# Up product ahead of the seven gate products, and all low parts of weights on POOL

## The edit

In a unit the up product now comes ahead of the seven gate products, on TensorE and in the ring. POOL makes the low parts of the weight sums too, so that its order is the ring's, and DVE's `lo_sum` is gone. The scaling of the up tiles on DVE stays near the up product, except in the last unit, where it waits until POOL is done with `w_a21`, because these tiles lie on the same memory. The gating of all four tiles comes at the end of the unit. In the last unit the high and low parts of tiles 0 to 3 are made between the last steps, and those of the others after the last gate product. Some overlaid buffers are laid out anew.

```diff
-RING_A11, RING_S2, RING_A12, RING_S1, RING_S3, RING_S4, RING_A22 = range(PARTS)
+UPS = 4
+RING_A11, RING_S2, RING_A12, RING_S1, RING_S3, RING_S4, RING_A22 = range(UPS, UPS + PARTS)
...
 # sync: loads of a unit
                     j = 1 + 2 * unit
+                    for n in (j, j + 1):
+                        for a, b in G8:
+                            load(u_[:, bass.ds(l * KD + a, b - a), n * PAIR:(n + 1) * PAIR], (b - a, PAIR))
                     if unit:
-                        sp.wait_ge(sum_lo, ((2 * l + f) * UNITS + unit) * 4)
-                        sp.wait_ge(lo_made, lows[0] - 4)
+                        sp.wait_ge(lo_made, lows[0] - UPS)
...
 # gpsimd
                 for unit in range(UNITS):
-                    base = ring[0]
+                    plain(UPS)
                     lo(w_a11[:, :])
-                    ring[0] = base + RING_A12
+                    lo(w_s2[:, :])
                     lo(w_a12)
-                    ring[0] = base + RING_A22
+                    lo(w_s1[:, :])
+                    lo(w_a21[:, :])
+                    lo(w_s2[:, :])
                     lo(w_a22[:, :])
-                    plain(4)
...
 # scalar, after the SiLU of the first two tiles
                 sums = C.now(sum_made)
-                rounded_held(0, w_a11[:, :])
-                rounded_sum(sums, 2, w_s2[:, :])
-                rounded_held(3, w_a12)
+                ring(AHEAD)
...
 # scalar, in a unit
+                    ring()
...
+                    rounded_held(0, w_a11[:, :])
+                    rounded_sum(sums, 2, w_s2[:, :])
+                    rounded_held(3, w_a12)
                     rounded_sum(sums, 1, w_s1[:, :])
...
+                    if last:
+                        ring()
+                        act_high(2)
+                        silu(slice(0, 2), slice(HALF, S))
+                        act_high(2)
+                        silu(slice(2, 4), slice(0, HALF))
+                    else:
+                        silu(slice(0, 2), slice(HALF, S))
+                        ring()
+                        silu(slice(2, 4), slice(0, HALF))
...
+                act_high(2)
                 act.wait_ge(product, C.now(product))
-                act_high(6)
-                ring()
-                act_high(6)
-                ring()
-                act_high(8)
-                ring()
-                act_high(2)
+                act_high(KF - 6)
...
 # vector, in a unit
-                    lo_sum(base + RING_S1, w_s1[:, :])
+                    if not last:
+                        for m in range(2):
+                            up_scaled(t + m, UP_BANKS[0][m])
+                    if not last:
+                        for m in range(2):
+                            up_scaled(t + 2 + m, UP_BANKS[1][m])
+                    dve.wait_ge(lo_made, SLOTS + base + RING_S2 + 1)
...
-                    lo_sum(base + RING_S3, w_a21[:, :])
...
+                    if last:
+                        dve.wait_ge(lo_made, SLOTS + base + RING_S3 + 1)
+                        for m in range(4):
+                            up_scaled(t + m, UP_BANKS[m // 2][m % 2])
...
-                    lo_sum(base + RING_S4, w_s2[:, :])
...
                     scaled(first, right)
+                    if last:
+                        act_low(0, 2)
...
                     scaled(second, left)
+                    if last:
+                        act_low(2, 4)
+                    for m in range(4):
+                        up_gated(t + m, m, C.next(silu_made, 4) - 1 if m == 0 else C.now(silu_made))
...
-                act_low(18, KF)
+                act_low(4, KF)
...
 # tensor
                 for unit in range(UNITS):
-                    strassen()
                     for banks in UP_BANKS:
                         pair(G8, KD, banks, h_hi, h_lo, for_dve, False)
+                    strassen()
```

More of the change, by code:

```diff
@@ L96 @@
 XR_CHUNKS = (KR // 2) * len(G8) + 1
-UNIT_CHUNKS = PARTS + 4
+UNIT_CHUNKS = UPS + PARTS
 FFN_CHUNKS = 4 + UNITS * UNIT_CHUNKS + (KD // 2) * len(G22)
@@ L227, in trunk @@
         u4 = u4[:, :]
-        w_a22, t_hi, t_lo, w_s1, w_s2 = views(("w_a22", [P, CW], F32), ("t_hi", [P, 4, 4, HALF], F32R),
-                                              ("t_lo", [P, 4, 4, HALF], F32R), ("w_s1", [P, CW], F32),
-                                              ("w_s2", [P, CW], F32))
+        w_a22, w_s1, w_s2, t_hi, t_lo = views(("w_a22", [P, CW], F32), ("w_s1", [P, CW], F32), ("w_s2", [P, CW], F32),
+                                              ("t_hi", [P, 4, 4, HALF], F32R), ("t_lo", [P, 4, 4, HALF], F32R))
         _, hx, tf, w_a11, w_a21 = views(("pad_hx", [P, KF + FIRST, S], F32), ("hx", [P, KD, S], F32),
@@ L308, in trunk @@
             **{f"band_loaded{n}": band_loaded[n] for n in range(BANDS_HELD)}}
-        product, sum_made, sum_lo = sem("product"), sem("sum_made"), sem("sum_lo")
+        product, sum_made = sem("product"), sem("sum_made")
         held_loaded = [sem(f"held_loaded{n}") for n in range(4)]
@@ L312, in trunk @@
         t_step, t_made, t_high, t_split = sem("t_step"), sem("t_made"), sem("t_high"), sem("t_split")
-        counted.update({"product": product, "sum_made": sum_made, "sum_lo": sum_lo, "gate_scaled": gate_scaled,
+        counted.update({"product": product, "sum_made": sum_made, "gate_scaled": gate_scaled,
                         "t_step": t_step, "t_made": t_made, "t_high": t_high,
@@ L422, in ffn @@
                     held(3, w_a12, j, 1)
[L423 to L426, removed]
+                    lows[0] += PARTS
                 pairs(w_down, KF, l, 0, KD // 2, G22)
@@ L692, in ffn @@
                 sums = C.now(sum_made)
-                rounded_held(0, w_a11[:, :])
-                rounded_sum(sums, 2, w_s2[:, :])
-                rounded_held(3, w_a12)
+                ring(AHEAD)
                 def silu(tiles, toks):
+                    act.wait_ge(gate_scaled, C.next(gate_scaled))
                     nc.scalar.activation(gates4[:, tiles, toks], gates4[:, tiles, toks], ACT.Silu
@@ L708, in ffn @@
                     last = unit == UNITS - 1
+                    ring()
+                    for banks in UP_BANKS:
+                        for b in banks:
+                            C.step(bank_read[b])
+                    rounded_held(0, w_a11[:, :])
+                    rounded_sum(sums, 2, w_s2[:, :])
+                    rounded_held(3, w_a12)
                     rounded_sum(sums, 1, w_s1[:, :])
@@ L717, in ffn @@
                     rounded_sum(sums, 4, w_s2[:, :])
-                    act.wait_ge(gate_scaled, C.next(gate_scaled))
                     silu(slice(0, 2), slice(0, HALF))
@@ L721, in ffn @@
                     ring()
-                    act.wait_ge(gate_scaled, C.next(gate_scaled))
                     silu(slice(2, 4), slice(HALF, S))
                     ring()
-                    act.wait_ge(gate_scaled, C.next(gate_scaled))
-                    silu(slice(0, 2), slice(HALF, S))
-                    ring()
-                    act.wait_ge(gate_scaled, C.next(gate_scaled))
-                    silu(slice(2, 4), slice(0, HALF))
-                    ring()
+                    if last:
[8 more added lines that the diff above has]
+                        silu(slice(2, 4), slice(0, HALF))
                     C.step(sum_made, 4)
                     sums = C.now(sum_made)
[L733 to L739, removed]
-                act.wait_ge(product, C.now(product))
-                act_high(6)
-                ring()
-                act_high(6)
-                ring()
-                act_high(8)
-                ring()
-                act_high(2)
+                act_high(2)
+                act.wait_ge(product, C.now(product))
+                act_high(KF - 6)
                 if behind:
@@ L1109, in renewed @@
                 summed(t)
[L1111 to L1115, removed]
             def tees(gain):
@@ L1158, in third_sum, with up_scaled @@
                                             ).then_inc(sum_made, C.made(sum_made))
-                def up_scaled(m, t, b):
+                def up_scaled(t, b):
                     dve.wait_ge(for_dve, C.next(for_dve))
@@ L1164, in up_scaled, with up_gated @@
                                             ).then_inc(bank_read[b], C.made(bank_read[b]))
-                def up_gated(m, t, b, silus):
+                def up_gated(t, m, silus):
                     dve.wait_ge(silu_made, silus)
-                    dve.wait_ge(bank_read[b], C.now(bank_read[b]))
+                    for b in (2, 3, *UP_BANKS[0], *UP_BANKS[1]):
+                        dve.wait_ge(bank_read[b], C.now(bank_read[b]))
                     nc.vector.tensor_tensor(act_raw[:, t, :], act_raw[:, t, :], gates4[:, m, :], ALU.mult
@@ L1181, in ffn @@
                 t_low(T1, 3)
-                sums_held(0)
                 t_low(T3, 1)
-                third_sum()
-                lo_sum(base + RING_S2, w_s2[:, :])
```

(22 more changed lines are left out.)

## What the kernel has to compute

```python
def swiglu(h, w_gate, w_up, w_down):
    return (jax.nn.silu(h @ w_gate) * (h @ w_up)) @ w_down
...
x = x + 0.5 * swiglu(rms_norm(x, norm_ffn1[l]), ffn1_w_gate[l], ffn1_w_up[l], ffn1_w_down[l])
```

## Where the time went without the edit

| | before |
|---|---|
| median of 3 runs | 2633.54 us (2631.8 to 2634.66) |
| profiled execution, time and span | 2630.59 us, 2628.8 us |
| PE, TensorE matmul, busy | 2582.2 us (98%) |
| DVE, VectorE, busy | 1384.7 us (53%) |
| ACT, ScalarE, busy | 1148.1 us (44%) |
| POOL, GpSimd, busy | 1139.9 us (43%) |
| mean granted TensorE clock | 0.993 of full speed |

### One profiled run, no edit

One profiled execution on the slowest core, in us unless ns is written; L12 is line 12 of the kernel. 1 busy time (PEld: TensorE's weight loads), 2 busy tenths in 40 slices (PEclk: granted clock), 3 DMA queues, 4 the chain that ended last, 5 costly groups with the idle time before them and its releaser, 6 DMA issues.

```text
span 2628.8 us, 32724 instructions
## 1 busy us (share of the span) xinstructions
PE 2582.2 (98%) x13244; PEld 2170.2 (83%) x13244; DVE 1384.7 (53%) x1949; ACT 1148.1 (44%) x1691; POOL 1139.9 (43%) x458
## 2 busy tenths in 40 slices
PE   7999999999999999999989999999999999999999
PEld 6898887878876779898879988878888778799887
DVE  7767327651345357664187771368413453676720
ACT  5334335743546443334243342467435463433421
POOL 2545544455431334545434554444453314353553
PEclk8999999999999999999999999999999999999999
DMA  4432634423323232323232423253233232242322
GB/s 131 128 96 78 224 98 113 113 90 110 92 74 92 92 104 81 112 81 104 90 113 80 129 64 101 85 133 101 83 114 92 69 101 89 88 129 65 109 88 76
DMA packets 258668, 263.76 MB, mean 100 GB/s; under 512 B 9574, under 2 KB 243174, under 8 KB 258518
## 3 DMA queue, kind: packets, MB, share of 16 engines
q1 hardware_dynamic: 253178, 251.65, 31.6%
q10 hardware_dynamic: 5340, 10.02, 1.3%
HBM read 252.25 MB, written 10.57 MB: 100 GB/s over the span
## 4 chain that ended last, share of the span: by engine, by line
PE 87%; DVE 9%; ACT 2%; DMA 1%; issue 1%; SPq 0%; ACTq 0%; DVEq 0%
PE ps L1633 21%; PE ps L1638 21%; PE ps L1637 21%; PE ps L1741 5%; PE ps L1746 5%; PE ps L1745 5%; PE ps L1913 1%; PE ps L1971 1%; PE ps L1986 1%; DVE scan L1437 1%; PE ps L1931 1%; PE ps L1936 1%; PE ps L1935 1%; DVE scan L1429 1%; DVE scan L1434 1%; DVE hx L1120 1%
## 5 line engine op out<-in xcount | busy, mean ns | idle before, releaser
L578 POOL TENSOR_TENSOR wlo<-raw,whi 128x1024 fp32r<-128x1024 f32 x386 | 980.6, 2550 | 1012.7 <-ACT whi L622 1012.7
L1633 PE MATMUL ps<-h_lo,whi 128*128 128x512 f32 x1632 | 639.2, 392 | 5.6 <-DVE y L1369 5.6
L1638 PE MATMUL ps<-h_hi,wlo 128*128 128x512 f32 x1632 | 636.6, 390 | 0.0
L1637 PE MATMUL ps<-h_hi,whi 128*128 128x512 f32 x1632 | 636.4, 390 | 0.0
L622 ACT ACTIVATE whi<-raw 128x1024 fp32r<-128x1024 f32 x386 | 405.0, 1053 | 519.3 <-PE ps L1633 470.1
L1633 PEld LDWEIGHTS ps<-h_lo,whi 128*128 128x128 f32 x1632 | 307.1, 188 | 74.8 <-issue 11.3
L1638 PEld LDWEIGHTS ps<-h_hi,wlo 128*128 128x128 f32 x1632 | 307.1, 188 | 64.4
L1637 PEld LDWEIGHTS ps<-h_hi,whi 128*128 128x128 f32 x1632 | 307.4, 188 | 62.7
L1633 PE MATMUL ps<-act_lo,whi 128*128 128x512 f32 x704 | 274.0, 389 | 0.0
L1638 PE MATMUL ps<-act_hi,wlo 128*128 128x512 f32 x704 | 273.9, 389 | 0.0
L1637 PE MATMUL ps<-act_hi,whi 128*128 128x512 f32 x704 | 273.9, 389 | 0.0
(11 more groups left out here) (232 smaller groups left out, 4412.5 us busy)
## 6 DMA issues: line engine op xcount, KB each, us to landing
raw<-in_w_in SPq DMA_DIRECT2D x124, 512.0 KB
raw<-in_w_up SPq DMA_DIRECT2D x88, 512.0 KB
raw<-in_w_down SPq DMA_DIRECT2D x80, 512.0 KB
w_a<-in_w_gate SPq DMA_DIRECT2D x60, 512.0 KB, 5.1
tmp<-in_w_gate SPq DMA_DIRECT2D x20, 512.0 KB, 7.1
rel_band<-rel_rows ACTq DMA_DIRECT2D x1, 8192.0 KB, 39.8
raw<-in_w_up_b SPq DMA_DIRECT2D x16, 512.0 KB
raw<-in_w_out SPq DMA_DIRECT2D x16, 512.0 KB
```

The costliest lines, as they stand in the source:

```text
L578: nc.gpsimd.tensor_tensor(wlo[:, s, :], src, whi[:, s, :].bitcast(F32), ALU.subtract).then_inc(lo_made, 1)
L1633: ins = pe.matmul(ps[:, b, :], w_hi, x_lo, start=start, stop=False)
L1637: pe.matmul(ps[:, b, :], w_hi, x_hi, start=False, stop=False)
L1638: return pe.matmul(ps[:, b, :], w_lo, x_hi, start=False, stop=stop)
```

## A guess before measuring

TensorE was taken to bound the kernel, its products unchanged, so only its waits count: 2633.5 - 7.8 (sum waits gone) + 17 (end of the last unit) = 2643 us, range 2629 to 2657.

## Measured

Change in run time: +0.77%.

The changed kernel took 2654.07 us (median of 4 runs, 2652.92 to 2654.5) against 2634.10 us for the kernel before (4 runs, 2631.8 to 2634.84): a ratio of 1.0077, 95% interval 1.0059 to 1.0094. That is 20 us more, inside the range and on the side that was forecast; the likeliest time given was 11 us too low.

The account below looks back on a forecast made before the run.

Parts of the forecast that it names:

- the side that was forecast: Whole kernel: slower than before, chance 0.62, against 0.14 for faster and 0.24 for within 0.2%.
- The 7.8 us of waits for low parts of weight sums go: Feed-forward parts: four plain up chunks, 5.4 us each, now precede the first sum, so TensorE's 7.8 us of waits vanish.
- The 23.7 us at the start of the parts stay and only change their name: Start of each part: TensorE still waits for POOL's low part of the first weight chunk, now an up chunk; 23.7 us.
- 2.5 to 5 us of waiting per part at the start of the down product: End of last unit: DVE's adding, scaling, gating and low parts after the last gate product make TensorE wait 2.5 to 5 us.
- About 1 us more per part from the late reading of the up banks: Last unit: DVE reads the up banks late, delaying a SiLU and the last weight chunk, 1 us or so.
- POOL's parts in the other units cause no wait: Other units: POOL's seven parts of 2.5 to 3.4 us start three chunks ahead, so no wait is expected.
- its main term: End of the last unit, four parts: 14 to 24 us of added waiting, of which 17 were taken.

## Looking back

### Why the prediction was right or wrong

The main cause of the loss: with the gate product last, ScalarE and DVE make the high and low parts of the activations while TensorE already wants them, and no longer beneath an up product. At the start of the down product TensorE lost 31.6 us in the four parts: each time it was 6.3 us late when the third tile's low part was ready (25.0 us in all, 19.6 of them seen as idle time), and the lower granted clock behind these waits, 0.50, cost 6.6 us more. The rest of the kernel became 9.3 us faster, which leaves the 22.3 us by which the profiled span grew.

That the tail is the cause is shown by a kernel whose first two tiles of the down product's result are computed from other data that are ready, and in which ScalarE rounds the next weight chunks between the high parts. It took 2618.8 to 2631.1 us, with a median of 2625.8, against 2632.1 us for the kernel before beside it and 2654.1 for the changed one. In its trace TensorE had no wait at the start of three of the four down products; in the third part one of 7.4 us for POOL was left.

Point by point:

- *The 7.8 us of waits for low parts of weight sums go.* Right: TensorE has no wait in the gate products after the change. Besides, some 3.6 us of TensorE's busy time went outside the down products, which the prediction did not count; one cause that the traces show is a stretch of lower clock (0.57 over 4 us) that stood behind such a wait of 2.04 us before.
- *The 23.7 us at the start of the parts stay and only change their name.* Right: 25.6 us, on the first up chunk. The 1.9 us more are 0.8 us in the first part and 1.0 in the third, where POOL's low part of that chunk now runs beside DVE and takes 3.34 us in place of 2.34.
- *2.5 to 5 us of waiting per part at the start of the down product.* The idle time was 4.6 to 5.0 us, at the upper end, but TensorE was 6.3 us late, as six matmuls at half clock stood between the waits and filled the rest. The reason was half right. It named the chain of addition, scaling and gating behind the last product; but TensorE waited for tiles 0, 1 and 2, which need none of it. Tiles 0 and 1 waited for ScalarE's place in line and for POOL's hold on DVE (2.1 us for a low part beside POOL, 0.61 without), tile 2 for its place behind the last addition, which itself stood behind these two. The prediction also gave the first four tiles 5.4 us of TensorE's time. They are all wanted within the first 12 matmuls, 2.7 us: the second wait came three matmuls behind the first, and the third three behind that.
- *About 1 us more per part from the late reading of the up banks.* Wrong: no wait in the gate products, 0 us in place of some 4. DVE did read the banks late, at 244.46 us in the first part, but TensorE waited for neither a bank nor a chunk there.
- *POOL's parts in the other units cause no wait.* Right: TensorE has none there, and with the sums' low parts put back on DVE the time was 2654.3 us, the same.
- *The sum.* The time lay within the range, but its main term was mis-sized: 17 us were taken for the tail, with 14 to 24 as bounds, and 31.6 came. Of this 25.0 us are late low parts, priced too low, and 6.6 us are the lower clock behind the waits, for which the sum had no term. The rows of the kernel before show such a clock at its own start, where the matmul after the wait of 11.77 us is recorded with 0.58 us, at a granted clock of 0.50, and later ones of its size with 0.28. The time stayed inside the range because the range was wide and the rest of the kernel gained 9.3 us where 7.8 were forecast.

The theory formed after the traces, that the place of the parts in the programs was all, fell too in its simple form. With other, ready data for the first two tiles of the result alone the kernel took 2660.4 us, as the fourth weight chunk of the down product then came 7.4 us late; with the parts of ready tiles made early it took 2650.2 us. Two limits lay within a fraction of a microsecond of each other: in the changed kernel POOL's low part of that fourth chunk was ready at 281.28 us, and TensorE began the chunk at 281.54. And with the three chunks rounded between the high parts as well, on the true data, it was 2647.3 us, for POOL and DVE then slowed one another. So it is shown where the loss lies, and that it is three engines' work that must pass at one time; that no order can avoid it is not shown.

### What to carry to other kernels

The product that comes last before a dependent stage hides that stage's preparation. Ask what ran beneath it before moving it, not only what its own results feed. When a wait is found, look for the next chunk or tile behind it before pricing its removal: here a wait of 5 us per part hid another limit of 7 us. A wait on TensorE is to be counted with the slower clock after it, 1.3 to 2.0 us more per part here. And when the runs of a kernel fall into two groups, their median can be a time that no run had.

### What the runs showed of the hardware

DVE and POOL, each with two inputs from SBUF, don't share the time evenly: one holds and the other stands. Two DVE low parts beside POOL took 4.25 us. A burst of 18 kept to 0.61 us each and took 10.92 us, although POOL began a low part 3.4 us before its end; POOL's took 5.65 us. Another, begun 0.8 us ahead of such a burst, took 13.93 us in place of 2.4. With instructions back to back the holder kept its hold to the end of the burst, and which engine held it differed between parts of one execution: in another part DVE's 18 took 21.95 us and POOL's low parts 2.5 us each. This agrees with the Trainium skill, "SBUF — State Buffer", section "Who interferes with whom", by which a DVE instruction with two SBUF inputs contends with a GpSimd instruction that reads SBUF; and with its section "🔬 SBUF: two separate sides", by which the pair of ports is an exclusive lock. There it is held for the whole instruction; here POOL did not get in between the instructions of such a burst either.

The granted clock fell to 0.50 behind a wait of 2.96 us, after TensorE had been busy without a wait for over 200 us. With small matmuls put into part of the waits it fell about 4 us later, although no wait was then longer than 1.6 us.
